# A decoder layer's opening reordered: gates and their weights ahead of the attention queries

### What is the reference?

```python
u = rmsnorm(x, norm_mix_w)                       # x: 4096 tokens x 1024 on each core
hq, hf, hi, hg, att = split(u @ w_in)            # 512, 512, 512, 512, 768 columns
f = lb + (1 - lb) * sigmoid(hf)
o = hgrn2(q=hq * 128**-0.5, k=1 - f, v=hi, log_f=log(f))   # 4 heads, state 128x128
o_hg = rmsnorm(o, hg_norm_w) * silu(hg)          # "gates"
aq, ak, av = split(att + b_attn)                 # 8 heads of 64, 2 key/value heads
o_att = window_attention(aq, ak, av, window=128, sinks)
h = x + concat(o_hg, o_att) @ w_out
v = rmsnorm(h, norm_ffn_w)
gate = conv3(v @ w_gate) + conv_b
h = h + (silu(gate) * (v @ w_up)) @ w_down
out = rmsnorm(h, final_norm_w)
```

### Which lines change?

In the opening, the four gate products and their evictions move ahead of the attention queries; GpSimd issues the loads of their weights (`L2 L3`) in the middle of its list in place of its end, so the tokens of tile 1 and `L4`, `L5`, `L10` go behind them; the first vector work on GpSimd (`b0 b1`) comes ahead of its last three loads. VectorE does the decay work `b3` ahead of the second query's eviction. On the queue of SyncE the key turnings `k2 k3` come ahead of the token loads `l2 l3`, and the first of these now waits until the last tokens of tile 1 have landed; so do the loads of w_out, which waited for others before. In the second tile's lists one norm and one transfer each move by a place. A piece `X` is defined and used in no list.

```diff
@@ -46,20 +46,19 @@
 FIRST = {
     "pe": """
-T-4 W0 T-3 W1 T-2 W2 T-1 W3 f0 f1 f2 f3 v0 v1 v2 v3 q0 q1 q2 q3 j0 j1 T0 j2 j3 T1 ak av T2 g0 g1 T3 g2 g3
+T-4 W0 T-3 W1 T-2 W2 T-1 W3 f0 f1 f2 f3 v0 v1 v2 v3 q0 q1 q2 q3 g0 g1 g2 g3 j0 j1 T0 j2 j3 T1 ak T2 av T3
 """,
     "act": """
-n-4 n-3 n-2 n-1 T-4 T-2 Y f0 f1 e0 f2 v0 e1 v1 v2 f3 v3 e2 n0 e3 j0 j1 T0 n1 j2 j3 T1 n2 ak n3 fx
-T2 g0 g1 T3 g2 g3
+n-4 n-3 n-2 n-1 T-4 T-2 Y f0 f1 e0 v0 f2 e1 v1 v2 f3 v3 e2 e3 g0 g1 g2 g3 n0 j0 j1 n1 T0 j2 n2 j3 T1 n3 fx ak T2 T3
 """,
     "dve": """
-c-4 c-3 c-2 c-1 T-3 T-1 Y b0 b1 b2 q0 q1 b3 q2 c0 q3 fx c1 c2 av c3
+c-4 c-3 c-2 c-1 T-3 T-1 Y b0 b1 b2 q0 b3 q1 q2 q3 fx c0 c1 c2 c3 av
 """,
     "pool": """
-L0 L1 L8 L9 L6 L7 l-2 L4 l-1 L5 l0 L10 l1 b0 b1 L2 L3 b2 b3
+L0 L1 L8 L9 L6 L7 L2 L3 L4 l-2 L5 l-1 b0 b1 l0 L10 l1 b2 b3
 """,
     "sp": """
-l-6 l-5 l-4 l-3 l-2 l-1 l0 l1 k0 k1 l2 k2 l3 k3 w4 w5
+l-6 l-5 l-4 l-3 l-2 l-1 l0 l1 k0 k1 k2 k3 l2 l3 w4 w5
 """,
 }
 
@@ -93,7 +92,7 @@
 p1 u2 j0 a30 j1 a31 s3 o2 u3 j2 r2 j3 p2 y01 y10 y11 o3 ak p3 r3 q3 g0 g1 g2 g3 y20 av y21
 """,
     "act": """
-s0 f0 a01 f1 a10 v0 v1 a11 e0 o0 s1 v2 n0 r0 e1 a20 f2 f3 o1 a21 s2 v3 r1 e2 n1 a30 s3 j0 j1 o2
+s0 f0 a01 f1 a10 v0 v1 a11 e0 o0 s1 v2 r0 n0 e1 a20 f2 f3 o1 a21 s2 v3 r1 e2 n1 a30 s3 j0 j1 o2
 a31 r2 j2 n2 j3 e3 o3 fx n3 ak r3 g0 g1 g2 g3
 """,
     "dve": """
@@ -104,7 +103,7 @@
 s0 O0 O1 O2 O3 x00 x01 b0 s1 b1 s2 x10 x11 m0 P0 x20 b2 x21 m1 s3 b3 P1 m2 x30 x31 P2 m3
 """,
     "sp": """
-k0 i0 w2 k1 t0 l0 k2 i1 t1 l1 l2 t2 l3 i2 i3 k3 t3 z0 w3 z1 z2 w4 w5
+k0 i0 w2 k1 t0 l0 k2 i1 t1 l1 i2 l2 t2 l3 i3 k3 t3 z0 w3 z1 z2 w4 w5
 """,
 }
 
@@ -278,6 +277,8 @@
         return ("warm", n)
     if kind == "Y":
         return ("consts",)
+    if kind == "X":
+        return ("expset",)
     if kind == "P":
         return ("pre", 3 * t + n)
     return (NAMES[kind], t, n)
@@ -826,6 +827,8 @@
                     act(out=lnoml, in_=oml, func=AF.Ln)
                     line.wait_ge(setup["cst"], 16)
                     act(out=esink, in_=cst[:, C_SINK:C_SINK + 8], func=AF.Exp).then_inc(setup["act"], 1)
+                elif kind == "expset":
+                    act(out=stat[:, 63:64], in_=zero[:, 0:1], func=AF.Exp)
                 elif kind in ("na", "final"):
                     i = turn[piece]
                     ssq, rstd = stat[:, 4 * (i % 16):4 * (i % 16) + 1], stat[:, 4 * (i % 16) + 1:4 * (i % 16) + 2]
@@ -1166,8 +1169,7 @@
                 elif kind == "wout":
                     i = key[0]
                     line.wait_ge(*dma("kt", 0, 3))
-                    if i > 0:
-                        line.wait_ge(*dma("xl", 0, 2, 1))
+                    line.wait_ge(*dma("xl", 0, 1, 3))
                     eng.dma_start(out=wo[i][:], in_=wout_d[:, i * 2048:(i + 1) * 2048].rearrange("p (a b) -> p a b", b=512)).then_inc(s_wo[i], 16)
                 elif kind == "pre":
                     m, i = CAST_EARLY[key[0]]
@@ -1266,6 +1268,8 @@
                         continue
                     if n >= 8:
                         line.wait_ge(*ev("ubf", *norm_key(n - 2 if n >= 10 else n - 4)))
+                    if n == 8:
+                        line.wait_ge(*dma("xl", 0, 1, 3))
                     if k == 1:
                         line.wait_ge(*dma("hst", t, s))
                     signal(eng.dma_start(out=norm_in(*key)[:], in_=(h_d if k else x_d)[r0:r0 + P, :]), piece)
```

### What does the profiler show before the change?

The page is one execution under the profiler, slowest core; times in us unless marked ns, Lnnn a source line. Parts: engine busy times, 40 slices in busy tenths (PEclk is TensorE's granted clock), DMA queues, the critical chain, the costliest instruction groups (busy, mean ns, idle before and its releaser), DMA issues.

```text
span 1440.5 us, 25565 instructions; the slowest of 8 cores (1437.8 to 1440.5 us)
## 1 busy us (share of the span) xinstructions
PE 1421.4 (99%) x7895; PEld 672.3 (47%) x7895; DVE 808.0 (56%) x1237; ACT 665.1 (46%) x1210; POOL 609.9 (42%) x984
## 2 busy tenths in 40 slices
PE   7999999999999999999999999999999999999998
PEld 3444455454554544444444444444444444444444
DVE  4475565656557476546636636635744645654653
ACT  6787777767778575223323313413323323322322
POOL 5375463745547466324315414504423423422430
PEclk9999999999999999999999999999999999999999
DMA  9979768768875998650060071042043034013002
GB/s 190 219 122 204 156 154 185 144 159 145 188 139 153 171 201 218 196 160 16 11 171 24 1 161 45 1 124 81 1 106 85 16 59 132 15 39 123 30 1 88
DMA packets 127478, 159.59 MB, mean 111 GB/s; under 512 B 93809, under 2 KB 93937, under 8 KB 127346
## 3 DMA queue, kind: packets, MB, share of 16 engines
q1 hardware_dynamic: 117106, 121.53, 33.3%
q0 software_dynamic: 10096, 36.18, 14.1%
q10 hardware_dynamic: 144, 0.26, 0.0%
HBM read 127.53 MB, written 42.47 MB: 118 GB/s over the span
## 4 chain that ended last, share of the span: by engine, by line
PE 96%; ACT 1%; DVE 1%; issue 0%; POOL 0%; DMA 0%; ACTq 0%; SPq 0%; DVEq 0%; POOLq 0%
PE ps L797 42%; PE ps L811 21%; PE ps L677 15%; PE ps L786 8%; PE ps L707 3%; PE ps L758 1%; PE ps L768 1%; PE ps L698 1%; PE ps L687 1%; PE ps L728 1%; PE ps L740 0%; PE ps L747 0%; PE ps L662 0%; DMA xa<-x 0%; PE ps L717 0%
## 5 line engine op out<-in xcount | busy, mean ns | idle before, releaser
L797 PE MATMUL ps<-uT,wu 128*128 128x512 bf16 x1408 | 317.8, 379 | 0.0
L797 PE MATMUL ps<-uT,wg 128*128 128x512 bf16 x1408 | 316.8, 379 | 0.3 <-ACT R L950 0.2
L811 PE MATMUL ps<-wd,actT 128*128 128x512 bf16 (+1 forms) x1430 | 306.6, 376 | 0.0
L677 PE MATMUL ps<-uT,wi 128*128 128x512 bf16 x1024 | 234.8, 379 | 2.5 <-DVE qtT L1032 1.8
L811 PEld LDWEIGHTS ps<-wd,actT 128*128 128x128 bf16 x1430 | 139.8, 98 | 164.3
L797 PEld LDWEIGHTS ps<-uT,wu 128*128 128x128 bf16 x1408 | 137.3, 98 | 165.4 <-issue 0.7
L797 PEld LDWEIGHTS ps<-uT,wg 128*128 128x128 bf16 x1408 | 137.2, 98 | 165.6 <-issue 1.8
L1248 POOL TENSOR_SCALAR R<-R,csts 128x512 f32<-128x512 f32 x176 | 162.9, 925 | 86.9 <-ACT R L956 86.6
L950 ACT ACTIVATE R<-ps 128x512 f32<-128x512 f32 x176 | 104.0, 592 | 199.2 <-DVE R L1091 147.4
L1101 DVE TENSOR_TENSOR actT<-ps,R 128x512 bf16<-128x512 f32 x176 | 120.2, 688 | 134.9 <-PE ps L797 98.4
L956 ACT ACTIVATE R<-R 128x512 f32<-128x512 f32 x176 | 108.9, 627 | 187.2 <-DVE R L1091 149.3
(11 more groups left out here) (157 smaller groups left out, 1555.7 us busy)
## 6 DMA issues: line engine op xcount, KB each, us to landing
xr<-x SPq DMA_DIRECT2D x34, 512.0 KB, 4.8
h_mid<-xr SPq DMA_DIRECT2D x32, 512.0 KB, 5.3
xa<-h_mid SPq DMA_DIRECT2D x32, 512.0 KB, 7.3
xr<-h_mid SPq DMA_DIRECT2D x32, 512.0 KB, 5.5
out<-xr SPq DMA_DIRECT2D x31, 512.0 KB, 3.2
xa<-x SPq DMA_DIRECT2D x26, 512.0 KB, 5.6
wi<-w_in POOLq DMA_DIRECT2D x11, 512.0 KB, 18.3
w_down_cast<-w_down POOLq DMA_DIRECT2D x10, 512.0 KB, 7.9
```

What stands on the lines that cost most here:

```text
L677: ins = mm(ps[bank[piece][0]][:, 0:T], lhsT=wt[:, kc, m * P:(m + 1) * P], rhs=uT[t % 2][:, kc, :], start=(kc == 0), stop=(kc == KC - 1))
L797: ins = mm(ps[bank[piece][0]][:, 0:T], lhsT=wbt[w][:, kc, m * P:(m + 1) * P], rhs=vT[:, kc, :], start=(kc == 0), stop=(kc == KC - 1))
L811: ins = mm(ps[bank[piece][0]][:, 0:q1 - q0], lhsT=actT[:, c, s * P:(s + 1) * P], rhs=wbt[w][:, c % 4, q0:q1], start=(c == 0), stop=(c == N ...
```

### How fast was the old version?

| | us |
|---|---|
| median of 3 runs | 1443.65 (1443.49 to 1444.7) |
| profiled execution, its own time | 1442.06 |
| its span, slowest core | 1440.5 |
| TensorE busy in the span | 1421.4 (99%) |
| ScalarE, VectorE, GpSimd busy | 665.1, 808.0, 609.9 |

### What did the forecast say?

TensorE, busy 1421.4 of 1440.5 us, was taken as the bound, so only its waits and the start could give back. Terms -3.27 + 0.9 + 0.8 = -1.6 us, perhaps 0.4 more, gave 1441.7 us, range 1438.9 to 1445.0.

### Did it help?

The edit hardly moved the run time (+0.29%).

The kernel after took 1447.39 us (median of 12 runs, lowest 1446.68) against 1443.41 us of the kernel before on the same chip: ratio 1.0029, 95% interval 1.002 to 1.0037, so 4.0 us slower. Ratios leave out executions in the chip's slower state, in which the cores of a die run longer at a lower granted clock; medians hold all. The prediction was 1441.7 us, range 1438.9 to 1445.0. It lies outside, and on the other side.

The account below looks back on a forecast made before the run.

Parts of the forecast that it names:

- Step 1: Opening, 17 to about 64 us: three order-bound TensorE waits of 1.81, 0.68 and 0.78 us go, together 3.27 us.
- Step 2: Next tile's first turning: tokens three places later, about 46.4 us; turning can start near 50.8, TensorE arrives 49.9: wait 0.9.
- The forecast's own way to slower: Later tokens at 4.3 us a transfer: first turning waits about 6 us, time 1446; slower by over 0.2%, chance 0.17.
- Step 3: TensorE's clock in the opening: the prediction has no term for it.
- Step 4: Ahead of the first turning: a table change of 1.3 us, beside 3.1 us for norm and scaling.
- Step 5: Last turning: next tile's first product needs its copy of 1.03 us, 0.24 covered; new wait of about 0.8 us.
- Step 6: Behind 75 us: TensorE waits almost nowhere, so what is gained stays.

Follow-up runs that it names:

- the second run of the kernel after: The kernel after itself, unchanged, run once more on another chip than the first time: 1447.93 us, ratio 1.0031 to the kernel before.

### Why was the prediction wrong?

The change was to cost less in new waits than it gave back: three waits of 3.27 us gone, two new ones of 0.9 and 0.8. The measured time is 4.0 us longer (1447.39 against 1443.41 us).

**The main cause.** Three weight tiles, the two of the gates among them, went ahead of the next tile's token loads, and the first norm of that tile waits for two token loads, as these share a semaphore. The second of them landed at 49.9 us in place of 40.4 on the same core. TensorE was idle for 3.0 to 4.5 us ahead of the first turning, on all 8 cores. Behind that wait, or behind two shorter ones some 10 us later, it worked at 1.2 GHz for a while: 2.4 us of cost on average. With a semaphore of its own for the first part's tokens and nothing else changed, the kernel took 1444.99 us where the kernel after took 1447.93 and the kernel before 1443.48: two thirds of the loss. With products whose result nobody reads in that wait and in two short ones, the clock stayed full on all cores from 46 to 76 us, and from the first turning to a fixed product behind the last one every core took 18.2 us in place of 19.4 to 21.2.

Put into the forecast's terms, as means of the 8 cores in the profiles before and after:

| us | forecast | measured |
|---|---|---|
| old waits gone | -3.3 | -2.4 |
| new wait ahead of the first turning | +0.9 | +3.6 |
| new waits at the last turning and its copy | +0.8 | +1.8 |
| work at half clock | none | +2.4 |
| an earlier first product, and what comes behind the opening | none | -1.6 |

The measured terms come to 3.8, near the 4.0 of the time.

**Step 1, the three old waits go: right, but sized from one core.** They went: 80 products run without a wait. But the 1.81 us wait behind the last query was 1.7 or 1.8 us on two cores only; on the other six it was 0.4, with 0.2 ahead of the first turning. The profiled core is the slowest, and it was one of the two. So 2.4 us went on average and not 3.27.

**Step 2, the first turning waits 0.9 us: this step failed, by the price of the loads.** The tokens that the norm needs were to land at 46.4 us: the 38.8 at which the norm began in the trace before, and three places in the queue at 2.5 us each. The norm began at 48.8 us on average and at 49.95 on the profiled core. Everything behind that held: from the norm's start to the turning 4.56 us passed on that core (forecast 4.4), and TensorE arrived at 49.97 (forecast 49.9). The 2.5 us were a mean over nine loads, weights and tokens in turn. What went ahead were three weight tiles in a row, read as f32 and written as bf16, and these took 9.6 us, 3.2 each. Over the 8 cores the norm began 9.2 us later, not 7.5, and it had begun at 39.6 on average in the kernel before, not at 38.8.

**The reading behind step 2 was wrong too.** The 38.8 us were taken for the landing of the first part's tokens. These had landed at 34.2; 38.7 was the landing of the second part's, for which the norm waits as well. Both kernels wait so, and so the misreading did not put the sum off: it started from the right landing under the wrong name, and that was luck. But it hid the cheap way out, since tokens of the first part alone would have been there at 44.5 us, ahead of the end of ScalarE's gates at 47.2. The Trainium skill, "DMA: Bandwidth & Descriptors", section "Why a DMA increments its semaphore by 16 and not by 1", asks for "One semaphore per in-flight slot, not one per stream"; this kernel shares one safely, by waiting for both, and the trace shows the price: 44.5 us against 49.9.

**The forecast's own way to slower, later tokens at 4.3 us a load, had the right place and the right kind of cause.** The 4.3 came from the same misreading: the 13 us from 25.8 to 38.8 were shared among three loads, where five had landed. It made the wait 6 us (3.6 on average in the measurement) and had nothing for the clock (2.4). These two errors cancel, so its 1446 us lies near the measured 1447.4 in part by luck.

**Step 3, the price of the clock: not in the sum at all.** The kernel before had waits of up to 1.9 us here and full clock throughout; the sum took a wait to cost its own length. Here 3.0 to 4.5 us of wait, with two of 0.6 to 1.3 close to each other behind it, brought 1.7 to 3.0 us of slow work per core. The Trainium skill, "TensorE: Matmul & The Clock Gate", Part 1, describes a monitor that watches how busy the array is and passes half the pulses when it isn't. By that a wait can be paid twice, and the trace agrees: the granted clock was 0.50 behind the waits, and 1.00 once they held work.

**Step 4, the table change of 1.3 us ahead of the first turning: right.** It took 1.28 us inside the norm. With an exponential of one column placed ahead of the norm, the wait of TensorE was 1.9 to 2.6 us. The Trainium skill, "ScalarE: Activation LUTs", section "What ACT_TABLE_LOAD costs", has about 1283 ns for the load, as measured, and a drain of 1380 ns beside it, which the trace doesn't show: the next activation starts 1.29 us after the load does.

**Step 5, the last turning's copy holds up the next tile by 0.8 us: too low by 1.0.** The copy cost 1.03 to 1.27 us, and the last turning had a wait of 0.6 to 0.8 of its own, from the ScalarE chain of norms (the last tokens had been there since 55.4 us). Together they were 1.8 us on average.

**Step 6, what is gained or lost by 75 us stays: wrong by 1.3 us in the other direction.** Waits of 0.6, 0.4 and 0.2 to 1.25 us near 76, 79 and 117 us went, new ones of 0.5 to 0.8 came near 89 us, and the rest of the kernel took 1369.5 in place of 1370.8 us.

What stays open: with the tokens back at their old places and the first norm ahead of the gates, the first wait was gone and 7 of 8 cores kept the clock from 46 to 76 us, yet the kernel took 1445.62 us, still 2.1 above the kernel before on that chip. Waits of 1.33 us ahead of the second turning (the table change, now in the second norm) and 0.8 to 1.9 ahead of the third (on four cores for the last pair of tokens) had come in its place, and the waits at the last turning and its copy were as in the kernel after. The four come to 4.4 us on average where the kernel before had 2.4. So part of the loss belongs to the new order itself, gates evicted between two uses of the other table and the turning at the end of the list. How much each costs alone was not tried.

### What carries over to other kernels?

Before a load is moved back in a queue, find which semaphore its reader waits on and with what count: loads that share one are all as late as the last of them. Price a queue by what will stand in it (here 3.2 us for each of three converted weight tiles in a row, where the mean over weights and tokens in turn was 2.5), and a wait of the matrix engine of some microseconds by more than its length, since the work behind it can run at half clock. And read a wait on all cores before it is put into a sum: the slowest core had 1.81 us where six of eight had 0.4.

### What was not expected of the hardware?

The half clock does not follow the length of the last wait alone. In the kernel after, the clock fell right behind a wait of 3.01 us on core 5, but on core 2, with 3.63, only some 12 us later, behind the last turning's wait of 0.84 and the copy's of 1.04; with the table change brought forward it fell behind 2.57 us on one core and not behind 2.20 on another; in the second run of the kernel after it fell behind 2.05. The last turning's wait and the copy's (0.83 and 1.0 to 1.4 us, 0.9 us of work apart) were followed by it on 1 core of 8 with the tokens one place earlier, on 4 of 8 with the semaphore apart, and on none where 3 and 5 products stood in them. The wait for a weight tile near 27 us shows the same: with the semaphore apart the clock fell behind it at 2.02 and 2.17 us on two cores and stayed full at 2.08 and 2.12 us on two others.
